# Other byte offsets, modulo 512, for the operands that stream past the split weights

## What was changed

The streamed operands, except the branch outputs, are put at offsets of their own from the split weights, modulo 512 bytes: `xh` 128, `xl` 256, `mh` 320, `ml` 384, `hh` 192, `hl` 224. `lvl` (masks) moves behind `cst`, and the arena, where the buffers of the stages overlay one another, now starts right behind the last fixed buffer. What follows a moved buffer shifts with it: `hh1` and `hl1` come to 320. No instruction changes but for its addresses.

```diff
--- before.py
+++ after.py
@@ -136,24 +136,28 @@
 
     h_end = {}
     K = 1024
+
+    def beside(offset):
+
+        top[0] += (base + offset - top[0]) % 512
     raw = place("raw", [P, SLOTS, PT * P])
     whi = place("whi", [P, SLOTS, PT * P], F32R)
     wlo = place("wlo", [P, SLOTS, PT * P], F32R)
-    lvl = place("lvl", [P, len(LEVELS), P], BF16)
-    top[0] = h_end["wlo"] + 2 * K - 64
+    beside(128)
     xh = place("xh", [P, KT, T], F32R)
+    beside(256)
     xl = place("xl", [P, KT, T], F32R)
     x = place("x", [P, KT, T])
     cst = place("cst", [P, NCC])
+    lvl = place("lvl", [P, len(LEVELS), P], BF16)
     par = place("par", [P, NPC])
     half = place("half", [P, 36])
     gq8 = place("gq8", [P, 4])
     rstd = place("rstd", [P, T])
     rtmp = place("rtmp", [P, T])
-    arena = h_end["wlo"] + 36 * K - 96
-
-
-    top[0] = arena
+    arena = top[0]
+
+
     lora = place("lora", [P, 2, T])
     sgw = place("sgw", [P, 4, P])
     z_rw = place("z_rw", [P, 8, T + 1])
@@ -206,18 +210,22 @@
 
 
     top[0] = arena
+    beside(320)
     mh = place("mh", [P, KT, T], F32R)
+    beside(384)
     ml = place("ml", [P, KT, T], F32R)
     mem = place("mem", [P, KT, T])
     mwk = place("mwk", [P, KT, T])
-    at16 = arena + 16 * K
+    at16 = h_end["ml"]
     ffn = top[0]
     upad = place("upad", [P, 2, 2, T + 2])
     cv = place("cv", [P, 2, 2, T])
     sgm = place("sgm", [P, 2, T])
     hid = place("hid", [P, 3, 2, T])
     rel = place("rel", [P, 3, 2, T])
+    beside(192)
     hh = place("hh", [P, 3, 2, T], F32R)
+    beside(224)
     hl = place("hl", [P, 3, 2, T], F32R)
     mrstd = place("mrstd", [P, T])
     poolw = place("poolw", [PGW, PG, 2, 2 * PGW])
```

## The computation

```python
def conv_glu_ffn(h, w_up, conv_w, w_down):      # first block
    up = causal_dwconv(h @ w_up, conv_w)
    gate, val = jnp.split(up, 2, axis=-1)
    return (jax.nn.silu(gate) * val) @ w_down

def sq_relu_mlp(x, w_up, w_down):               # second block, twice
    h = jax.nn.relu(x @ w_up)
    return (h * h) @ w_down

def second_block(x, mem, ...):
    for l in range(2):
        ...                                     # pooling or window attention, memory attention
        h = h + jnp.concatenate([main_out, mem_out], axis=-1) @ w_out[l]
        h = h + sq_relu_mlp(rmsnorm(h, norm_mlp[l]), w_up[l], w_down[l])
```

## The kernel as it stood

| | before |
|---|---|
| median of 3 runs (lowest to highest) | 1143.73 us (1137.82 to 1144.64) |
| the profiled execution | 1137.41 us |
| its span, mean granted clock | 1135.6 us, 0.971 |
| PE busy | 1035.4 us (91%) |
| PEld (weight loads) busy | 997.3 us (88%) |
| DVE busy | 711.4 us (63%) |
| ACT busy | 549.8 us (48%) |
| share of the chain that ended last | PE 75%, DVE 15%, ACT 7%, issue 2%, DMA 1% |

### Profiler output for the unedited kernel

How to read it: one execution, slowest core, us unless ns; L and a number is a source line. 1 busy time by engine, 2 the same in 40 slices (tenths; PEclk the granted TensorE clock), 3 DMA queues, 4 the chain that set the end, 5 groups by cost and what they waited for, 6 DMA issues and landing times.

```text
span 1135.6 us, 20186 instructions
## 1 busy us (share of the span) xinstructions
PE 1035.4 (91%) x8384; PEld 997.3 (88%) x8384; DVE 711.4 (63%) x857; ACT 549.8 (48%) x709; POOL 95.3 (8%) x64
## 2 busy tenths in 40 slices
PE   3997989899797999999878999999999679999998
PEld 2987789899687899999767999999998469999998
DVE  4677454654657777777785555555589835655554
ACT  4545344352544555556534444343465544544452
POOL 0050021100020000000244200000020002000000
PEclk9999999999998999999998999999999889999999
DMA  6544233234261564554332454545453105555551
GB/s 239 193 143 148 74 112 112 78 110 148 91 227 43 182 218 153 188 218 149 111 113 80 148 202 167 207 164 210 160 184 147 38 5 172 196 177 193 195 179 70
DMA packets 24802, 168.74 MB, mean 149 GB/s; under 512 B 2753, under 2 KB 3137, under 8 KB 5154
## 3 DMA queue, kind: packets, MB, share of 16 engines
q1 hardware_dynamic: 23616, 164.64, 41.5%
q10 hardware_dynamic: 1122, 3.17, 0.8%
HBM read 166.75 MB, written 1.05 MB: 148 GB/s over the span
## 4 chain that ended last, share of the span: by engine, by line
PE 75%; DVE 15%; ACT 7%; issue 2%; DMA 1%; SPq 0%; ACTq 0%; DVEq 0%
PE G L544 11%; PE G L545 11%; PE G L546 11%; PE D L544 9%; PE D L546 9%; PE D L545 9%; DVE wlo L1521 3%; ACT whi L1073 2%; PE M L546 2%; PE M L544 2%; PE M L545 2%; PE D L719 1%; DVE cv L1865 1%; PE M L705 1%; PE M L723 1%
## 5 line engine op out<-in xcount | busy, mean ns | idle before, releaser
L1521 DVE TENSOR_TENSOR wlo<-raw,whi 128x2048 fp32r<-128x2048 f32 (+1 forms) x156 | 360.2, 2313 | 149.7 <-ACT whi L1073 149.6
L544 PE MATMUL G<-xh,whi 128*128 128x256 f32 (+1 forms) x1264 | 364.3, 288 | 25.8 <-DVE xl L1543 12.3
L545 PE MATMUL G<-xl,whi 128*128 128x256 f32 (+1 forms) x1264 | 356.8, 282 | 0.0
L546 PE MATMUL G<-xh,wlo 128*128 128x256 f32 (+1 forms) x1264 | 356.6, 282 | 0.0
L1073 ACT ACTIVATE whi<-raw 128x2048 fp32r<-128x2048 f32 (+1 forms) x156 | 295.5, 1896 | 79.0 <-PE D L546 78.6
L544 PEld LDWEIGHTS G<-xh,whi 128*128 128x128 f32 (+1 forms) x1264 | 242.2, 192 | 33.1 <-issue 16.6
L545 PEld LDWEIGHTS G<-xl,whi 128*128 128x128 f32 (+1 forms) x1264 | 240.9, 191 | 1.4 <-issue 1.2
L546 PEld LDWEIGHTS G<-xh,wlo 128*128 128x128 f32 (+1 forms) x1264 | 240.8, 191 | 0.0
L544 PE MATMUL D<-hh,whi 128*128 128x256 f32 x688 | 192.3, 280 | 1.8 <-DVE wlo L1521 1.2
L546 PE MATMUL D<-hh,wlo 128*128 128x256 f32 x688 | 192.0, 279 | 0.0
L545 PE MATMUL D<-hl,whi 128*128 128x256 f32 x688 | 192.0, 279 | 0.0
(11 more groups left out here) (364 smaller groups left out, 1509.0 us busy)
## 6 DMA issues: line engine op xcount, KB each, us to landing
raw<-wall_dram SPq DMA_DIRECT2D x152, 1024.0 KB, 4.9
raw<-wnarrow_dram SPq DMA_DIRECT2D x4, 768.0 KB, 4.3
x<-x_dram SPq DMA_DIRECT2D x4, 256.0 KB, 5.9
mem<-mem_dram ACTq DMA_DIRECT2D x1, 1024.0 KB, 5.3
out_dram<-x SPq DMA_DIRECT2D x4, 256.0 KB, 2.4
poolw<-pool_w_dram ACTq DMA_DIRECT2D x1, 576.0 KB, 7.2
cst<-cst_dram ACTq DMA_DIRECT2D x1, 416.0 KB, 8.6
lora<-lora_dram ACTq DMA_DIRECT2D x1, 256.0 KB, 6.5
```

What stands on the lines that cost most here:

```text
L544: mm(out, w_h, hi, start=start, stop=False, skip_group_check=skip)
L545: mm(out, w_h, lo, start=False, stop=False, skip_group_check=skip)
L546: return mm(out, w_l, hi, start=False, stop=stop, skip_group_check=skip)
L1521: signal(tt(wlo[:, pan.slot, 0:w], raw[:, pan.slot, 0:w], f32(whi[:, pan.slot, 0:w]), SUB), "w_lo")
```

## Expected

The prediction took TensorE's pace of starting matmuls as the bound. About 7,490 moved matmuls times 0 ns added nothing to about 1,143 us; it forecast 1,144 us, range 1,127 to 1,172 us.

## Timing with the edit

Run time went up by 1.6%.

| | before | after |
|---|---|---|
| median of 4 runs each | 1144.18 us (1137.82 to 1146.89) | 1159.57 us (1155.16 to 1161.31) |
| ratio | | 1.0156, 95% interval 1.0125 to 1.0188 |
| the profiled execution, its span | 1137.41 us, 1135.6 us | 1155.16 us, 1153.4 us |
| mean granted clock | 0.971 | 0.969 |
| PE busy | 1035.4 us | 1057.9 us |

The kernel is slower by 1.56% by the ratio, by 15.4 us or 1.35% by the medians (inside the interval), and by 17.8 us by the two spans. TensorE alone got slower: 22.5 us more busy, of which 4.7 us come back as shorter pauses.

A forecast was written before the change was run, and what follows sets the result against it.

The forecast's parts named there:

- likeliest case: Whole kernel: time within 1% of before, chance 0.50, with 1,144 us forecast.
- That TensorE sets the time and nothing else changes: Dense stretches: TensorE busy 20.00 of 20.00 us; no instruction, wait, transfer or size differs, only the pace of matmul starts could count.
- Three distances, no difference that counts: Kernel before: one matmul's median is 281 ns at 416, 281 at 448, 279 at 64; so 7,490 matmuls times 0 ns.
- Something other than the distance makes that gap: Two 20 us stretches, same buffers and distances, 116.3 and 111.7 ns a matmul: the distance modulo 512 does not cause it.
- The way to a slower end: Middle distances make weight load and stream collide: 7,490 matmuls at 4.6 ns, 34 us, so 1,178 us; slower by over 1%: 0.33.

## Afterwards

### Why the prediction's range held and its likeliest case was wrong

The main cause of the slower time: TensorE starts its matmuls at a pace that depends on how far, modulo 512 bytes, the streamed operand lies from the weights, and at the new distances of `xh` (128) and `xl` (256) the mean gap from start to start is 119.4 ns where it was 115.9 ns at 448. (`xh` and `xl` are the high and low part of the normed input, which most tiles stream. At 448 a stretch runs in one of two even rhythms, with mean gaps of 113.3 or 117.8 ns, and 115.9 ns is their mixture.) That is 3.5 ns on 4,848 matmuls, by this estimate 17 of TensorE's 22.5 us of extra busy time. With these two operands alone at the new distances the kernel took 1155.18 us against 1135.89 us (ratio 1.0185, 1.0146 to 1.0223), and with all six operands back at 448, in the new order of buffers, 1139.37 us against 1139.26 us (ratio 0.9999).

- **That TensorE sets the time and nothing else changes: right.** PE's busy time went from 1035.4 to 1057.9 us and VectorE's stayed at 711.4 us. The time outside PE's busy time fell by 4.7 us, from 100.2 to 95.5 us, which the prediction had as zero.
- **"Three distances, no difference that counts": the step that failed.** The prediction put the cost of the distance at 0 ns, from three medians of record lengths (281 ns at 416, 281 ns at 448, 279 ns at 64). The new distances had no row, and they do cost: 119.4 ns a start for `xh` and `xl` in place of 115.9 ns. The row for 448 was also read in a slow stage only. The same matmul in two stages of the kernel before, 700 to 760 us and 980 to 1080 us:

```profile
L546 PE MATMUL D<-hh,wlo 128*128 128x256 f32 x84 | 23.6, 281 | 0.0
...
L546 PE MATMUL D<-hh,wlo 128*128 128x256 f32 x151 | 41.7, 276 | 0.0
```

  At 64 (117.8 ns), 416 (118.6 ns) and 448 in its slower rhythm (117.8 ns) the gaps are indeed nearly alike, but 448 had a second, quicker rhythm, 113.3 ns, which the dense stretches at 416 lacked.
- **"Something other than the distance makes that gap": half right.** Two stages with the same distances ran at 113.3 and 117.8 ns (the prediction's 111.7 and 116.3 ns, from counts that take in the matmuls at both edges of a stretch), and with all operands at 448 again the stretch at 400 to 520 us changed from one to the other, so the distance does not choose between the two. But of the distances tried, only 448 and 192 had the quick pace for whole stages, so the distance decides whether it is to be had. With the change 5% of the gaps are of 113 or 114 ns, where 38% were, and the stage that had run at 113.3 ns lost about 7 us of the 17.8 us of span: the 1,294 back-to-back gaps from 985 us on grew from 146.7 to 153.9 us. The prediction took the quick stage as a sign that the distance did nothing, where it was what could be lost.
- **The way to a slower end: right that a distance can slow each matmul, too large in size.** The prediction named a collision at the middle distances with 4.6 ns on each of 7,490 matmuls, 34 us. The mean was 3.0 ns (116.12 to 119.07 ns), 22 us of busy time and 15.4 us by the medians. The 4.6 ns were the step between two rhythms at one distance and no bound on what a distance costs: with `xh` and `xl` both at 256 the mean gap was 119.7 ns, 6.4 ns above the quick rhythm, and what kept the mean loss lower is that much of the kernel before was in the slow rhythm already. The forecast of 1,144 us was 15.6 us low; the range of 1,127 to 1,172 us held the time, but since its slow side came from that step, that it held is in part luck.
- **What was not thought of: the two parts can disturb each other.** The high and the low part of an operand take turns within a tile. With `hh` and `hl` both at 192 their matmuls had 114.0 ns. With `hl` moved to 224 and `hh` left where it was, `hh` had 117.3 ns and `hl` 121.9 ns. In the change this is the smaller share: 2,064 matmuls with 2.7 ns more, 5.6 us. For `xh` and `xl` it adds little: 118.8 ns with both at 128 and 119.7 ns with both at 256 would average to 119.1 ns, and the mixture had 119.4 ns. Both shares depend on which rhythm the kernel before happened to be in: over the profiles with these operands at 448, `xh` and `xl` had 115.1 to 116.7 ns and `hh` and `hl` 114.4 to 117.6 ns, which as an estimate makes the shares 13 to 21 us and 2 to 9 us.

Two rival readings fell. It is not the other moves in memory (ratio 0.9999 with only the distances put back), and not the absolute address: with every buffer 64 bytes further on and all distances kept, 1142.44 us against 1140.43 us (ratio 1.0016, 0.9987 to 1.0044), and only even gaps in the dense stretches.

What happens inside the engine stays open. A collision between the weight load and the stream would fit, as the two overlap in the trace (PE busy 1057.9 us and PEld 1020.5 us of a span of 1153.4 us) and only their distance counts, but no run shows the collision itself. The Trainium skill, in "TensorE: Matmul & The Clock Gate", section "Step-by-step: what each phase is for", gives TensorE two independent read ports, one for the streamed operand and one for the weights. Read plainly, the placement would then not matter; here it does, by 3.5 ns a matmul for `xh` and `xl`, and the measurement decides. The Trainium skill, in "TensorE: Matmul & The Clock Gate", section "Back-to-back issue gap", has 262 cycles for the isolated gap of a matmul of 256 columns, 109.2 ns at 2.4 GHz as an estimate; the quickest even rhythm here, with a weight load for each matmul, is 113.3 ns.

What chooses between the two rhythms is open too. In the profiles with the old distances the pace changes only where the even sequence is broken: at a pause, at a longer gap or matmuls of another shape, or at another operand. A pause is not needed: at 148.1, 201.6 and 253.0 us the kernel before went from gaps of 113 ns of `xh` at 448 straight to gaps of 117 to 119 ns of `hh1` and `hl1` at 64. The kernel before spreads over 11.7 us on one chip (1133.64 to 1145.37 us in 19 runs). The choice of rhythm could make that spread, but this is only argued: three profiles with these operands at the old distances or all at 448 have mean gaps of 115.35, 116.12 and 117.04 ns and spans of 1133.0, 1135.6 and 1141.4 us, one execution each.

### What to carry to other kernels

When a matmul-bound kernel's instructions fill TensorE without a gap, take the gap from start to start for each operand; if it is above the best that any stretch of the trace shows, the relative placement of the streamed operand and the weights is worth a run, and one run can try one distance per operand pair. Try the high and low part of a split operand at one distance first: for `hh` and `hl` moving one part alone cost about 5 ns a matmul, for `xh` and `xl` it made almost no difference. Compare distances by gaps and over several stages, since the length of the same record was 281 ns in one stage and 276 ns in another. A stage that runs quicker than its twin at the same placement shows what the placement allows, and what a change of it can lose.

### What the runs showed of the hardware

- The mean gap of 256-column fp32 matmuls with a weight load each, by the distance modulo 512 from the weights, both parts at that distance: 114.0 ns at 192 (`hh`/`hl`, and `hh1`/`hl1` in the same run), 117.8 at 320, 118.3 at 224, 118.6 at 416 (118.2 with everything 64 bytes further on), 118.8 at 128 and at 384, 119.7 at 256; in dense stretches at 448 either 113.3 or 117.8. `hh1` and `hl1`, some 170 gaps in a run, had 117.8 at 64 (116.9 with everything 64 bytes further on), and 119.8 at 0 in the run with the six operands at 448. Most distances were seen with one pair of operands only; whether `xh` and `xl` at 192 would have 114 ns too was not tried.
- Distances 256 bytes apart had about the same gap: 0 and 256 (119.8 and 119.7 ns), 64 and 320 (117.8 and 117.8), 128 and 384 (118.8 and 118.8), and 192 has the quick pace that 448 can have (114.0 and 113.3). So these figures would fit a period of 256 bytes as well as one of 512; none was made to tell them apart.
- At 448 the engine keeps an even rhythm of 113.3 or 117.8 ns through a dense stretch of a stage. Which one differed between two profiles of kernels with `xh`, `xl`, `hh` and `hl` at the same distances.
- A shift of 64 bytes of everything in SBUF did not bring uneven gaps into the dense stretches (all of 117 to 119 ns).
